# Caches laid out with channels on partitions, pages loaded by the sync engine, and compressed keys half a period ahead

## What was changed

The two paged caches and the window cache are rearranged before the launch, so that compressed-branch rows and the keys of the other two branches come with channels on the partitions; the values keep tokens on the partitions. One page of either cache is then 128 partitions of 2 KB. The sync engine reads each page number from SBUF into a register and issues one transfer for each page. The compressed-branch rows are spread by GpSimd into the order that the products read, in two buffers, one for keys and one for values; the turning, its copies and its bookkeeping go. The second layer of the compressing MLP is split, so that sample n+1's compressed keys come out and are normalised within period n; the values' part stays in period n+1. The window's probabilities are turned and multiplied with its values before the selection's scores are masked.

```diff
-def load_blocks(pool, I, blk, name, out, loaded):
-    src = I[name].rearrange("g (m p) c h d -> (g m) (p c h d)", p=CST)
-    pool.indirect_dma_start(out, None, src, bass.IndirectOffsetOnAxis(ap=blk[:, 0:1], axis=0)).then_inc(loaded, 16)
+def load_pages(sp, I, S, name, n, out, order, loaded):
+    for j in order:
+        page = sp.value_load(S.pages[0:1, bass.ds(n * NPG + j, 1)], min_val=0, max_val=N_POOL - 1)
+        sp.dma_start(out[:, j, :], I[name][bass.ds(page, 1)].rearrange("o p c -> p (o c)")).then_inc(loaded, 16)
...
 # phase_sample, sync engine
-            with sp.Fori(1, NS) as n:
-                sp.wait_ge(E["pv_mm"], n)
-                sp.dma_start(winr[:, :, :], win_src[bass.ds(n, 1)]...).then_inc(E["win_in"], 16)
+            ORDER = [0, 1, 2, 3, 8, 9, 10, 11, 4, 5, 6, 7, 12, 13, 14, 15]
+            def next_rows(m):
+                sp.wait_ge(E["xt_ok"], m * 8)
+                load_pages(sp, I, S, "cmp_pages", m, rows, range(NPG), E["rows_in"])
+            def next_keys(m):
+                sp.dma_start(win[:, :], I["win_rows"][bass.ds(m, 1)].rearrange("o p c -> p (o c)")).then_inc(E["win_in"], 16)
+                load_pages(sp, I, S, "sel_pages", m, sel, ORDER, E["sel_in"])
+            next_keys(0)
+            next_rows(1)
+            with sp.Fori(0, NS - 2) as n:
+                next_rows(n + 2)
+                sp.wait_ge(E["pv_mm"], n + 1)
+                next_keys(n + 1)
+            sp.wait_ge(E["pv_mm"], NS - 1)
+            next_keys(NS - 1)
...
 # phase_sample, GpSimd (copy_pieces, next_rows and next_sel go)
+            def spread(m, before):
+                for c in range(2):
+                    if before:
+                        hold(pool, E["hid_mm"], m * 2 - 1 + c, E["pass_pool"])
+                    for q in range(8 // KQ):
+                        at = (c * 8 + q * KQ) * (BKV * PAGE // CST)
+                        src = rows[:, :, at:at + KQ * BKV * PAGE // CST].rearrange("p j (g b) -> p g j b", b=PAGE // CST)
+                        pool.tensor_copy(xt[c][:, q * KQ:(q + 1) * KQ, :, :].rearrange("p k h (j b) -> p (k h) j b", b=PAGE // CST),
+                                         src).then_inc(E["xt_ok"], 1)
+            spread(0, False)
+            with pool.Fori(1, NS) as m:
+                hold(pool, E["rows_in"], m * (16 * NPG), E["pass_pool"])
+                spread(m, True)
...
 # phase_sample, TensorE (room, turn_pieces and turn_keys go; fill_in(c, ks) is products(n + 1, c, ks))
+                pe.wait_ge(E["qz_ok"], n + 1)
+                pe.wait_ge(E["win_in"], n * 16 + 16)
...  # window scores, straight from the loaded keys
+                fill_in(0, [0])
+                second_layer(n, 1)
+                hold(pe, E["kc_done"], n + 1, E["pass_pe"])
...  # scores of the compressed keys, fill_in(0, [1]) to fill_in(0, [5]) between them
+                fill_in(0, [6, 7])
+                pe.wait_ge(E["sel_in"], n * (16 * NPG) + 16 * NPG)
+                score(n, 0)
+                score(n, 1)
+                fill_in(1, [0])
...  # window and compressed values
+                fill_in(1, [1])
+                if with_next:
+                    second_layer(n + 1, 0)
+                fill_in(1, [2, 3])
...  # probabilities of the selection turned, fill_in(1, [4]), products with its values
                 t.then_inc(E["pv_mm"], 1)
-                fill_in(1, [4, 5, 6, 7])
+                fill_in(1, [5, 6, 7])
...
 # phase_sample, VectorE: at the end of a period, ahead of the last sums and of the next period's query copy (qz_ok)
                 dve.tensor_tensor(acc[0:R, 0], acc[0:R, 0], bc(coef[0:R, 0, :], 2, BD), ALU.mult)
+                if with_next:
+                    compressed_keys(n + 1)
                 dve.wait_ge(E["pv_mm"], n + 1)
...
 # phase_prompt, sync engine (before: 8 small transfers of the page table, and one indirect transfer by GpSimd)
+            sp.dma_start(S.pages[:, :], I["page_table"].rearrange("n j -> (n j)").unsqueeze(0)).then_inc(E["page_in"], 16)
+            sp.wait_ge(E["page_in"], 16)
+            sp.wait_ge(E["xt_tr"], 16)
+            load_pages(sp, I, S, "cmp_pages", 0, S.stage[:, :].rearrange("p (j c) -> p j c", j=NPG), range(NPG), E["rows_in"])
```

More of the change, by code:

```diff
@@ L37 @@
 NPG = PAST // PAGE
+N_POOL = NS * NPG + NS * NPG // 4
 WIN = 512
@@ L1978, in _ @@
                     copy_out(u - 3)
[L1981 to L1998, removed]
 def phase_sample(nc, I, S):
@@ L2010, in phase_sample @@
         HW = WIN // 2
-        rows = S.stage[:, :].rearrange("p (a c) -> p a c", a=CST)
-        pieces = sb("pieces", [P, BKV, CST * BD])
+        KQ = 2
+        rows = S.stage[:, :].rearrange("p (j c) -> p j c", j=NPG)
+        xt1 = sb("xt1", [P, 8, BKV, M])
         sel = sb("sel", [P, NPG, KV2])
[L2014 to L2017, removed]
+        win = sb("win", [P, 2 * WIN + TT * BKV * BD])
+        xt = [S.spare[:, 0:8 * BKV * M].rearrange("p (k h m) -> p k h m", k=8, h=BKV), xt1]
         hid = sb("hid", [P, 2, BKV, M - 1])
+        tmp, kct = sb("tmp", [P, 4 * BD]), sb("kct", [P, 2, M - 1])
         SEL_AT = HW + SS
@@ L2057, in phase_sample @@
         block = ctx.enter_context(nc.Block())
[L2059 to L2067, removed]
         def strip(half, pr):
@@ L2107, in _ @@
         def _(pool):
[L2109 to L2147, removed]
@@ L2154, in _, with products @@
             ident = C("ident")
[L2156 to L2169, removed]
-                    p, half = c * BKV + i // 2, i % 2
-                    j = i if c == 0 else 19 + i
-                    room(seg, j)
-                    if half == 0:
-                        pe.wait_ge(E["piece_ok"], m * (2 * BKV) + p + 1)
-                    for q in range(4):
-                        k = half * 4 + q
-                        t = pe.transpose(bank[:, j % 3, q * M:(q + 1) * M], pieces[:, p % BKV, k * P:(k + 1) * P], ident)
-                    t.then_inc(E["turned"], 1)
-            def products(seg, c, ks):
-                if ks[0] == 0:
-                    pe.wait_ge(E["out_a"], seg.out_a(6 if c == 0 else 25))
-                    pe.wait_ge(E["out_d"], seg.out_d(7 if c == 0 else 26))
+            def products(m, c, ks):
                 out = bank[:, 3 if c == 0 else 7, 0:BKV * (M - 1)].rearrange("p (h m) -> p h m", h=BKV)
                 for k in ks:
+                    if k % KQ == 0:
+                        pe.wait_ge(E["xt_ok"], m * 8 + (c * 4 + k // KQ + 1))
                     for o in range(2):
-                        t = pe.matmul(out, S.w1[:, c, o * 8 + k, :], xt[:, k, :, o:o + M - 1], start=(k == 0 and o == 0),
+                        t = pe.matmul(out, S.w1[:, c, o * 8 + k, :], xt[c][:, k, :, o:o + M - 1], start=(k == 0 and o == 0),
                                       stop=(k == 7 and o == 1))
@@ L2209, in score, with second_layer @@
-            def score(seg, j):
-                pe.wait_ge(E["out_a"], seg.out_a(13 if j == 0 else 17))
-                pe.wait_ge(E["out_d"], seg.out_d(14 if j == 0 else 18))
+            def second_layer(m, c):
+                hold(pe, E["hid_ok"], m * 2 + (c + 1), E["pass_pe"])
+                for h in range(BKV):
+                    t = pe.matmul(bank[0:M - 1, 3 if c == 0 else 7, h * BD:(h + 1) * BD], hid[:, c, h, :], S.w2[:, c, :], start=True,
+                                  stop=True)
+                t.then_inc(E["out_mm"], 1)
@@ L2212, in score, with attend @@
+            def score(n, j):
                 for half in range(2):
                     for pr in range(2):
-                        t = pe.matmul(bank[strip(half, pr), 5 + j, :], qz[:, pr, :], kt[:, half * 2 + pr, :], start=True, stop=True)
+                        pages = (half * 2 + j) * 4
+                        t = pe.matmul(bank[strip(half, pr), 5 + j, :], qz[:, pr, :], sel[:, pages:pages + 4, pr * PAGE:(pr + 1) * PAGE],
+                                      start=True, stop=True)
                 t.then_inc(E["sc_mm"], 1)
-            def attend(seg, n, with_next):
+            def attend(n, with_next):
@@ L2220, in fill_in @@
                 def fill_in(c, ks):
                     if with_next:
-                        products(seg, c, ks)
-                pe.wait_ge(E["hid_ok"], n * 2 + 2)
-                for c in range(2):
-                    for h in range(BKV):
-                        at = (c * BKV + h) * BD
-                        t = pe.matmul(bank[0:M - 1, 7, at:at + BD], hid[:, c, h, :], S.w2[:, c, :], start=True, stop=True)
-                t.then_inc(E["out_mm"], 1)
-                fill_in(0, [0])
-                turn_keys(seg, n, (8, 9))
@@ L2258, in attend @@
                 t.then_inc(E["cs_mm"], 1)
-                fill_in(0, [4])
-                score(seg, 0)
+                fill_in(0, [2, 3])
                 hold(pe, E["cs_ok"], n + 1, E["pass_pe"])
                 pe.transpose(bank[0:M - 1, 4, 0:R], sc[:, :], ident[0:R, 0:R]).then_inc(E["pct_tr"], 1)
-                turn_keys(seg, n, (15, 16))
```

(184 more changed lines are left out.)

126 lines of the change are left out of this document (33 added, 93 removed).

## The computation

```python
# per sample n; a row is [key | value] x 4 heads x 64
rows = concat(cache_kv_cmp[page_table[n]], cmp_s[n])   # raw rows of the compressed branch
kc, vc = compress(rows)       # 127 blocks of 32 rows, stride 16: two-layer MLP, keys normed and rotated
p_c = softmax(q @ kc); o_c = p_c @ vc
imp = sum over heads (p_c) @ overlap                    # 33 blocks of 64 tokens
top = top_k(imp + forced, 16)
p_s = softmax(q @ k_sel of the top blocks); o_s = p_s @ v_sel     # rows of cache_kv_sel[page_table[n]]
p_w = softmax(q @ k_win); o_w = p_w @ v_win                       # cache_kv_win[n]
o = g_c * o_c + g_s * o_s + g_w * o_w

def compress(rows):
    sub = rows.reshape(M, 16, 2, HKV, HD)
    first = einsum('mpchd,cpde->mche', sub, w1[:, :16]); second = einsum('mpchd,cpde->mche', sub, w1[:, 16:])
    hid = silu(first[:-1] + second[1:] + b1)
    out = einsum('mche,ced->mchd', hid, w2)
    return rope(rmsnorm(out[:, 0], g), end), out[:, 1]
```

## Baseline

| what | value |
|---|---|
| median of 3 runs | 2076.85 us |
| span of the profiled execution | 2075.2 us |
| TensorE busy | 1912.7 us (92%) |
| VectorE busy | 712.8 us (34%) |
| ScalarE busy | 473.6 us (23%) |
| GpSimd busy | 227.0 us (11%) |
| moved by transfers | 281.79 MB, mean 136 GB/s |
| hardware queue of the sync engine (q1) | 101100 packets, 170.57 MB |
| GpSimd's software queue (q0) | 12928 packets, 109.54 MB |
| products of the samples' first layer (L2187) | 512 instructions, 234.3 us |
| transposes of the samples' pieces (L2177) | 512 instructions, 65.7 us |

### One profiled run, no edit

The page is one execution under the profiler, slowest core; times in us unless marked ns, Lnnn a source line. Parts: engine busy times, 40 slices in busy tenths (PEclk is TensorE's granted clock), DMA queues, the critical chain, the costliest instruction groups (busy, mean ns, idle before and its releaser), DMA issues. The chain is left out here.

```text
span 2075.2 us, 26135 instructions
## 1 busy us (share of the span) xinstructions
PE 1912.7 (92%) x9695; PEld 1154.3 (56%) x9695; DVE 712.8 (34%) x1620; ACT 473.6 (23%) x1032; POOL 227.0 (11%) x333
## 2 busy tenths in 40 slices
PE   5779999999999999997989999789889999999878
PEld 3345645564655565456864448655555555555467
DVE  3213232323242423240121314167652444444332
ACT  1311211211131112110011011246442333333310
POOL 0000100010001000100000000024352112111000
PEclk8879999999999999998999999779899999999989
DMA  9942561355135422635121236500024444443431
GB/s 299 387 155 72 201 215 43 120 180 187 43 143 183 162 80 106 229 116 219 41 81 41 81 59 245 169 26 2 1 79 186 177 179 173 182 178 123 138 88 43
DMA packets 119388, 281.79 MB, mean 136 GB/s; under 512 B 33320, under 2 KB 41966, under 8 KB 115543
## 3 DMA queue, kind: packets, MB, share of 16 engines
q1 hardware_dynamic: 101100, 170.57, 24.7%
q0 software_dynamic: 12928, 109.54, 13.2%
q10 hardware_dynamic: 5268, 0.36, 0.3%
HBM read 227.79 MB, written 60.86 MB: 139 GB/s over the span
## 5 line engine op out<-in xcount | busy, mean ns | idle before, releaser
L2187 PE MATMUL sample_bank<-area 128*128 128x508 f32 x512 | 234.3, 600 | 4.8 <-DVE area L2428 4.8
L1080 DVE SCALAR_TENSOR_TENSOR mlstm_cring<-mlstm_cring,mlstm_cur_old,mlstm_bank 128x512 f32<-128x512 f32 x128 | 87.1, 743 | 223.4 <-PE mlstm_bank L842 223.4
L2187 PEld LDWEIGHTS sample_bank<-area 128*128 128x128 f32 x512 | 92.0, 190 | 106.6 <-issue 98.7
L1368 PE MATMUL proj_bank<-stage,area 128*128 128x512 f32 x320 | 142.4, 603 | 6.3 <-ACT area L1445 6.3
L760 PE MATMUL mlstm_bank<-h,stage 128*128 128x272 f32 x512 | 126.7, 411 | 15.4 <-issue 10.9
L760 PEld LDWEIGHTS mlstm_bank<-h,stage 128*128 128x128 f32 x512 | 102.0, 200 | 39.3 <-issue 12.6
L815 PE MATMUL mlstm_bank<-h,stage 128*128 128x272 f32 x512 | 121.2, 395 | 0.0
L826 PE MATMUL mlstm_bank<-stage,h 128*128 128x512 f32 x256 | 114.1, 599 | 0.0
L815 PEld LDWEIGHTS mlstm_bank<-h,stage 128*128 128x128 f32 x512 | 96.0, 190 | 27.9 <-issue 9.1
L777 PE MATMUL mlstm_bank<-stage,h 128*128 128x512 f32 x256 | 110.9, 594 | 0.0
L1368 PEld LDWEIGHTS proj_bank<-stage,area 128*128 128x128 f32 x320 | 60.9, 193 | 87.5 <-issue 85.9
(11 more groups left out here) (513 smaller groups left out, 2709.1 us busy)
## 6 DMA issues: line engine op xcount, KB each, us to landing
stage<-in_a_w_in SPq DMA_DIRECT2D x16, 2048.0 KB, 8.9
mlstm_cring<-in_state_C SPq DMA_DIRECT2D x32, 1024.0 KB, 5.5
o_Cs<-mlstm_cring POOLq DMA_DIRECT2D x32, 1024.0 KB, 4.7
stage<-in_a_ada_w SPq DMA_DIRECT2D x4, 2048.0 KB, 12.6
sample_winr<-in_cache_kv_win SPq DMA_DIRECT2D x8, 1024.0 KB, 5.3
o_win_s<-in_cache_kv_win SPq DMA_DIRECT2D x1, 8128.0 KB
stage<-in_w_kv SPq DMA_DIRECT2D x3, 2048.0 KB, 7.7
act_scratch<-mlstm_szt POOLq DMA_DIRECT2D x4, 1088.0 KB, 8.3
```

The source lines that it names most:

```text
L1080: dve.scalar_tensor_tensor(c, c, cur_old[:, n:n + 1], bank[:, b_big("outer", n * KH + k), :], ALU.mult, ALU.add).then_inc(E["c_new"], 1)
L1368: last = pe.matmul(o, h[:, k, a * P:(a + 1) * P], w[:, k, :], start=(k == 0), stop=(k == KD - 1))
L2187: t = pe.matmul(out, S.w1[:, c, o * 8 + k, :], xt[:, k, :, o:o + M - 1], start=(k == 0 and o == 0), stop=(k == 7 and o == 1))
```

## Expected

TensorE was taken to bound the kernel while samples are worked. 2077 - 87 (seven periods) - 10 (first and last sample) + 14 (per-period allowances) + 5 (first sample) came near 1999; the forecast said 1995 us, range 1970 to 2045.

## Measured

Run time went down by 2.9%.

The kernel after takes 2017.49 us (median of four runs, 2014.68 to 2021.82), beside 2078.88 us for the kernel before in the same rounds: ratio 0.9712, 95% interval [0.9691, 0.9733]. It is some 60 us faster. The forecast was 1995 us, with a range of 1970 to 2045.

The account below looks back on a forecast made before the run.

Parts of the forecast that it names:

- allowances of 2: Per period: about 1 us for VectorE normalising the next compressed keys, and 1 us of waiting for pages.
- 87 less 14 and 5: Seven periods give 87 us; 14 us come back from the per-period allowances and 5 us at the first sample.
- TensorE sets the end, and its work falls to 40 us a period: Sample loop: TensorE busy 51.83 of 52.4 us; turning goes, 29.5 us of products stay, period falls to about 40 us.
- The turning: TensorE's transposes a period: 8.3 us compressed rows, 4.1 selected keys, about 1 window keys; counted as 12.4 with overlap.
- GpSimd copies as much as before and stays hidden: GpSimd's copies in the sample loop: same amount as before, hidden, so no time was added for them.
- One microsecond a period for normalising the next compressed keys between two periods: VectorE normalises the next sample's compressed keys ahead of the query copy TensorE waits for: about 1 us a period.
- The sync engine's 33 issues: 33 transfers a period, 32 after a register read; issue and read may take 1.2 us together to fit 40 us.
- The other side: Read and issue take 2.0 us: period 66 us, kernel near 2170 us; break-even 1.59 us; chance of slower 0.11.
- allowance of 1 us a period for pages: Sample loop: 1 us a period allowed for waiting for cache pages to arrive.
- Five microseconds of wait at the first sample: Start of the samples' phase: 5 us added to the forecast at the first sample.
- The rival that the pace of issues holds the period: Follow-up theory: the sync engine's 33 issues keep the period at 46 us instead of 40; no chance given.

## Afterwards

### Why the forecast's direction and range held, and where its sum missed

The kernel got faster by some 60 us (2078.88 to 2017.49) because 104 transposes of cache rows a sample left TensorE, which had been busy for 51.83 of a period's 52.40 us. With 104 transposes put back, without their copies and waits, the kernel took 2063.99 us. The forecast said faster and 1995 us: the way was right and the time lay in its range, but the kernel ended 22 us above it. The period from one sample to the next fell from 52.4 to about 46 us at most samples, where 40 and allowances of 2 had been forecast. With GpSimd's copies cut short it fell to 40.10, so nearly all that was missing in a period had a cause that the forecast had ruled out. That the time still lay well inside the range is in part luck: the seven periods gave 40 us where 68 were counted (87 less 14 and 5), and the first and the last sample 21 where 10 were.

- **TensorE sets the end, and its work falls to 40 us a period.** Right for the work. Without stalls the new period holds 39.6 us of it. The turning was put at 12.4 us; the transposes put back cost 11.4, and the two kernels' busy times in undisturbed periods differ by 51.83 - 39.60 = 12.2.
- **GpSimd copies as much as before and stays hidden.** This step failed, and it is the main cause of the shortfall. The volume is the same, and behind the first sample TensorE waits for none of GpSimd's copies, but these, about 1 us each in blocks of four, now fall on the border between two samples, where VectorE runs a chain of short operations that TensorE waits for. There three operations of 128x2 elements took 0.99, 0.91 and 0.62 us instead of 0.16 each, and four query copies 2.69 instead of 0.72. At five borders TensorE waited 4.3 to 4.9 us. With the copies cut to 8 columns (later samples' products then read the first sample's rows) and nothing else changed, the waits for VectorE fell to about 0.5 us, the period to 40.10 us and the kernel to 1979.46 us. The Trainium skill, page "SBUF — State Buffer", section "Who interferes with whom", says that a VectorE instruction with two inputs in SBUF, or in a mode that takes the second port pair, and a GpSimd instruction that reads SBUF exclude each other, and that the second to issue waits until the first is through. The trace agrees: the 0.99 us end with a copy of 1.04 us, while two operations with one input in PSUM kept their 0.49 us under a running copy.
- **One microsecond a period for normalising the next compressed keys between two periods.** Half of that by itself: 0.5 us of wait is left where the copies are short. But these 4.1 us of VectorE's work used up the slack that would have hidden the stretch. With the keys normalised in an earlier gap, and GpSimd's copies whole, TensorE waited for VectorE at no border and the kernel took 1983.58 us. So the long wait needs both, and taking away either leaves at most 0.5 us of it.
- **What a wait costs behind it.** This was not in the sum. After the wait of 4.94 us the granted clock averaged 0.75 over the next 6.7 us, a mixture of 1.2 and 2.4 GHz, and four products took 3.03 us in place of 1.97; after 0.5 us it stayed at 1.00. A period of 46.75 us is 39.6 of work, 4.53 of wait and 2.6 of slower clock. The seven periods together, 323.4 us, are 277.2 of work (7 times 39.6), 25.0 of waits at the borders, 8.8 of wait for the second sample's rows and 12.3 in which the same work took longer at a lower granted clock; with the short copies they took 291.9.
- **The sync engine's 33 issues.** The forecast could not price the register read and asked for at most 1.2 us a page; a page took 1.13, of which the issue is 0.338. The other side, 2.0 us a page and 2170 us, did not come. The read by that is 0.80 us with its address arithmetic. The Trainium skill, page "DMA: Bandwidth & Descriptors", section "Latency and other measured facts", gives a floor of about 600 ns for a tensor load; the trace agrees, as 0.80 us lies above it. In the middle of the loop TensorE waits for no page, so the forecast's allowance of 1 us a period for pages went unused.
- **Five microseconds of wait at the first sample.** It was 8.82 us, with the slower clock behind it: the first 33 issues start only with the samples' phase, and the second sample's rows come last among them. The last sample's wait for its selection rows rose as well, from 3.4 to 7.2 us. The first and the last sample still gave 21 us where 10 were counted: no piece is turned any more ahead of the first product (14.8 us), and no keys in the last sample (6.3).

The rival that the pace of issues holds the period is out: with all 33 issues and short copies the period was 40.10 us, and with a sample's rows in a single transfer that leaves out the page table, 15 issues and 16 register reads fewer a period, the kernel still took 1994.00 us, because at every second border the copies met VectorE's chain again. The pace matters at one remove: pages set when rows land, 41 to 42 us after a sample's last product with its values, and so where GpSimd's copies fall.

### What to carry to other kernels

When a change takes work off the engine that sets the end, look again at what the other engines do at the places where it waits for them: an unchanged amount of GpSimd's work can move into a time where it holds up VectorE. Count chains of short VectorE operations between two periods with each operation stretched by up to the length of the GpSimd instruction beside it (here to 0.99 us beside copies of 1.04), and put work that has a choice into a gap where VectorE is idle. Transfers that are fast enough on average still decide, by when they land, what runs beside what.

### What the runs showed of the hardware that had not been expected

- An operation of 0.16 us on VectorE with both inputs in SBUF took 0.62 to 0.99 us while GpSimd copied 128x1024 elements in 1.04 us; operations with one input in PSUM, and the reduction over SBUF (0.82 us beside a copy, 0.80 without), did not change.
- Each of the five waits of TensorE of 4.3 to 4.9 us was followed by slower products, 3.76 us for four of them in place of 1.97 at the border of 1719.06 us; with a sample's rows in a single transfer, one border had the first scores at full speed after 4.53 us and slower products right behind them (3.66 us).
- Page transfers on the sync engine, with each page number read from SBUF, were issued one every 1.13 us, three times the issue alone (0.338 us).
